# First attention scores issued within stage 1, last queries and keys turned in other banks, and two waits of the product stage moved

## The diff under test

The first step's scores are issued between z2 and z3 of the last tile, and the second step's after the first of the last two q and k turns. The row maxima, exponential, reciprocals and scalings of step 0 move into the last turn of stage 1 on their engines; step 0 has probability buffers of its own. The last two tiles' q and k are turned in banks 4 to 7. The spatial weights are turned ahead of the last turn. The waits of a's and d's first gate pair for `ya_ready` and `conv_done` move from the start of the pair to its block p11.

```diff
+        first_prob = [RY[:, 1024 * u:1024 * u + 1024] for u in range(2)]
+        qk_late = [PS[:, 4 + 2 * s:6 + 2 * s, :].rearrange("p a (b n) -> p (a b) n", n=P) for s in range(2)]
...
 # GpSimd, last turn
                     power(ln_cols(1, s)[:, 7:8], 1, var_ready, n0 + 3 if ahead else 3 * t + 4 - s)
+                    if s and not ahead:
+                        scale(steps[0])
                     pool.wait_ge(v_normed, t + 1)
...
 # ScalarE
                     if s == 1 and group is not None:
                         modulate(i + 1, 0, group)
+                    if s == 1 and group is None:
+                        exp(steps[0])
                     act.wait_ge(z3_done, t + 1)
...
             turn(PROMPT_PAIRS, None)
-            for s in range(2):
-                keep_qk(PAIRS - 1, s)
+            keep_qk(PAIRS - 1, 0, qk_late)
+            scale(steps[0])
+            keep_qk(PAIRS - 1, 1, qk_late)
...
 # VectorE
                     if ahead:
                         ln_x_apply(s, t + 1, n0 + 2, False)
+                    elif s:
+                        row_max(steps[0])
...
+                    if s and not ahead:
+                        for u in range(2):
+                            invert(steps[0], u)
                     dve.wait_ge(v_gelu_ready, t + 1)
...
-            turn(PAIRS - 1, False)
-            own.settle()
             dve.wait_ge(ws_turned, 1)
             dve.tensor_copy(wsT, ws_ps).then_inc(ws_turned, 1)
+            turn(PAIRS - 1, False)
+            own.settle()
...
 # TensorE
+                        if s == 1 and not more and dst is z2:
+                            scores(steps[0])
...
-            turn(PAIRS - 1, False)
-            for s in range(2):
-                turn_qk(PAIRS - 1, s, False)
             pe.wait_ge(ws_in_sem, 16)
             for g in range(4):
                 last = pe.transpose(ws_ps[:, g, :], ws_in[:, g, :], ident[:, :])
             last.then_inc(ws_turned, 1)
-            pe.wait_ge(qk_copied, TILES)
+            turn(PAIRS - 1, False)
             pe.wait_ge(z_copied, 2 * TILES)
+            turn_qk(PAIRS - 1, 0, qk_late)
+            scores(steps[1])
             pe.wait_ge(v_gelu_ready, TILES)
+            pe.wait_ge(ws_turned, 2)
+            turn_qk(PAIRS - 1, 1, qk_late)
             pe.wait_ge(h_joined, TILES)
-            pe.wait_ge(ws_turned, 2)
...
-            scores(steps[0])
             for st in steps:
-                if st.n + 1 < STEPS:
+                if st.n and st.n + 1 < STEPS:
                     scores(steps[st.n + 1])
                 turn_prob(st)
...
-                        if not n and name == "p11":
+                        if name == "p11" and pr is FIRST_OF[2]:
                             pe.wait_ge(mod2_rows_copied, 1)
+                        elif name == "p11" and pr is FIRST_OF[0]:
+                            pe.wait_ge(ya_ready, 8)
+                        elif name == "p11" and pr is FIRST_OF[3]:
+                            pe.wait_ge(conv_done, 4)
...
                 if pr is FIRST_OF[0]:
-                    pe.wait_ge(ya_ready, 8)
                     pe.wait_ge(spatial_used, TILES)
-                if pr is FIRST_OF[3]:
-                    pe.wait_ge(conv_done, 4)
                 pair(pr)
```

More of the change, by code:

```diff
@@ L426, in cols, with prob @@
                 return slice(self.tile * P, self.tile * P + P)
+            def prob(self, u):
+                return (prob[self.n % 2][u] if self.n else first_prob[u])[:, 0:self.keys]
         steps = [Step(n) for n in range(STEPS)]
@@ L610, in power, with scale @@
                 pool.tensor_tensor(cols, cols, half[:, 0:n], ALU.pow).then_inc(rstd_ready, 1)
+            def scale(st):
+                v = st.n % 2
+                pool.wait_ge(inverse_ready, 2 * st.n + 1)
+                pool.tensor_scalar(st.prob(0), st.prob(0), inverse[:, 2 * v:2 * v + 1], None, ALU.mult).then_inc(scaled_by_pool, 1)
             def turn(i, ahead, front=False):
@@ L653, in _ @@
             turn(PAIRS - 1, False)
[L655 to L659, removed]
+            for st in steps[1:]:
+                scale(st)
             for g, w in enumerate(WINDOWS):
@@ L801, in modulate, with keep_qk, exp, scale @@
                 last.then_inc(h_tile_ready, 1)
-            def keep_qk(i, s):
+            def keep_qk(i, s, turned=tp):
                 act.wait_ge(qk_turned, 2 * i + s + 1)
-                act.activation(qT[:, :, ds(i * 256 + s * P, P)], tp[s][:, 0:4, :], ACT.Copy)
-                act.activation(kT[:, :, ds(i * 256 + s * P, P)], tp[s][:, 4:6, :], ACT.Copy).then_inc(qk_copied, 1)
+                act.activation(qT[:, :, ds(i * 256 + s * P, P)], turned[s][:, 0:4, :], ACT.Copy)
+                act.activation(kT[:, :, ds(i * 256 + s * P, P)], turned[s][:, 4:6, :], ACT.Copy).then_inc(qk_copied, 1)
+            def exp(st):
+                v = st.n % 2
+                for u in range(2):
+                    act.wait_ge(score_max_ready, 2 * st.n + u + 1)
+                    if st.n >= 2:
+                        act.wait_ge(prob_turned, 2 * halves[st.n - 1])
+                    act.activation(st.prob(u), score_ps[u][:, 0:st.keys], ACT.Exp,
+                                   bias=small[:, u:u + 1], scale=HD ** -0.5,
+                                   accum_out=sums[:, 2 * v + u:2 * v + u + 1]).then_inc(exp_done, 1)
+            def scale(st):
+                v = st.n % 2
+                act.wait_ge(inverse_ready, 2 * st.n + 2)
+                p = st.prob(1)
+                act.activation(p, p, ACT.Copy, scale=inverse[:, 2 * v + 1:2 * v + 2]).then_inc(scaled_by_act, 1)
             def turn(i, group):
@@ L850, in copy_turned @@
                                    PS[:, bank, 0:nb * P].rearrange("p (b n) -> p b n", n=P), ACT.Copy).then_inc(probT_by_act, 1)
[L852 to L866, removed]
             def keep_part(chunk):
@@ L876, in _ @@
             act.wait_ge(qk_rotated, TILES)
[L877 to L882, removed]
+            for st in steps[1:]:
+                before = steps[st.n - 1]
+                copy_turned(before)
+                for chunk in before.chunks[:1]:
+                    keep_part(chunk)
                 exp(st)
-                if before:
-                    for chunk in before.chunks[1:]:
-                        keep_part(chunk)
+                for chunk in before.chunks[1:]:
+                    keep_part(chunk)
                 scale(st)
@@ L1048, in _, with row_max, invert @@
             dve.tensor_scalar(modT[:, 8:16, :], modT[:, 8:16, :], 1.0, None, ALU.add).then_inc(mod_ready, 1)
+            def row_max(st):
+                for q, at in enumerate(st.pieces):
+                    dve.wait_ge(scores_done, pieces[st.n] + q + 1)
+                    for u in range(2):
+                        found = small[:, 4 + 2 * u + q:5 + 2 * u + q]
+                        own.did(dve.tensor_reduce(found, score_ps[u][:, at:at + min(512, st.keys)], AX.X, ALU.max))
+                        if q + 1 == len(st.pieces):
+                            own.settle()
+                            dve.tensor_scalar(small[:, u:u + 1], found, small[:, 4 + 2 * u:5 + 2 * u], -HD ** -0.5, ALU.max, ALU.mult).then_inc(score_max_ready, 1)
+            def invert(st, u):
+                at = 2 * (st.n % 2) + u
+                dve.wait_ge(exp_done, 2 * st.n + u + 1)
+                dve.reciprocal(inverse[:, at:at + 1], sums[:, at:at + 1]).then_inc(inverse_ready, 1)
             def turn(i, ahead):
@@ L1111, in _ @@
                 own.leave(PAIRS - 2)
+            dve.wait_ge(ws_turned, 1)
+            dve.tensor_copy(wsT, ws_ps).then_inc(ws_turned, 1)
             turn(PAIRS - 1, False)
             own.settle()
-            dve.wait_ge(ws_turned, 1)
-            dve.tensor_copy(wsT, ws_ps).then_inc(ws_turned, 1)
             dve.wait_ge(qk_turned, TILES)
@@ L1165, in out @@
                 dve.tensor_copy(y0[:, st.y_k, st.cols()], o_ps).then_inc(y_c_ready, 1)
-            for st in steps:
+            for st in steps[1:]:
                 row_max(st)
-                before = steps[st.n - 1] if st.n else None
-                if before:
-                    copy_turned(before, 0)
+                before = steps[st.n - 1]
+                copy_turned(before, 0)
                 invert(st, 0)
-                if before:
-                    for f in range(1, before.half):
-                        copy_turned(before, f)
+                for f in range(1, before.half):
+                    copy_turned(before, f)
                 invert(st, 1)
@@ L1579, in _, with scores, turn_qk @@
                     summed(lambda j: mod_ps[:, 4 * (m - 1) + j, :], part_sb[(m - 1) % 2]).then_inc(mod_summed, 1)
-            def turn_qk(i, s, more=True):
+            def scores(st):
+                if st.n:
+                    pe.wait_ge(exp_done, 2 * st.n)
+                else:
+                    pe.wait_ge(qk_copied, T_PROMPT // P)
+                for at in range(0, st.keys, 512):
```

(22 more changed lines are left out.)

## The computation

```python
h = _ln(x) * (1 + sc1) + sh1
z = jnp.dot(h, w_in[l])
ya = _spatial_gating(z[..., OFF_A:OFF_B], ...)    # u, v
yb = _multiscale_pool(z[..., OFF_B:OFF_C], ...)
yc = _attention(z[..., OFF_C:OFF_D], ...)         # q, k: RMS norm and rotary; softmax per 128 queries
yd = _short_conv(z[..., OFF_D:OFF_G], ...)        # bg * conv3(cg * xd)
gates = sigmoid(z[..., OFF_G:]).reshape(B, T, 4, D_MODEL)
merged = (gates[:, :, 0] * dot(ya, p_a) + gates[:, :, 1] * dot(yb, p_b)
          + gates[:, :, 2] * dot(yc, p_c) + gates[:, :, 3] * dot(yd, p_d))
y = jnp.dot(merged, w_o[l])                       # then LayerNorm and a 16-expert layer
```

## Baseline

| | before |
|---|---|
| time, median of 3 | 2708.53 us |
| profiled execution, its own time | 2707.89 us |
| span of that profile | 2706.0 us |
| TensorE busy (PE) | 2549.1 us, 94% |
| VectorE (DVE) | 910.7 us, 34% |
| ScalarE (ACT) | 430.0 us, 16% |
| GpSimd (POOL) | 407.5 us, 15% |
| mean granted TensorE clock | 0.972 |
| chain that ended last: PE / POOL / DVE / DMA / ACT | 87 / 4 / 3 / 2 / 2% |

### Profiler output for the unedited kernel

How to read it: one execution, slowest core, us unless ns; L and a number is a source line. 1 busy time by engine, 2 the same in 40 slices (tenths; PEclk the granted TensorE clock), 3 DMA queues, 4 the chain that set the end, 5 groups by cost and what they waited for, 6 DMA issues and landing times.

```text
span 2706.0 us, 33061 instructions
## 1 busy us (share of the span) xinstructions
PE 2549.1 (94%) x13492; PEld 1826.0 (67%) x13492; DVE 910.7 (34%) x1687; ACT 430.0 (16%) x809; POOL 407.5 (15%) x510
## 2 busy tenths in 40 slices
PE   6998999999999999989999999749999999999993
PEld 3554666677777777767777754348788878887882
DVE  2556775322333323533223247740000000000004
ACT  1234775100100000000010002100000000000003
POOL 1333443000044000000000012101111111111102
PEclk8998999999999999999999999869999999999997
DMA  7002004201010101111021042437876787778754
GB/s 260 24 16 78 1 2 157 86 24 39 16 53 26 39 24 32 44 27 47 24 63 47 8 180 101 164 122 253 275 269 241 247 281 267 242 247 281 258 196 165
DMA packets 217053, 333.15 MB, mean 123 GB/s; under 512 B 7024, under 2 KB 97424, under 8 KB 216960
## 3 DMA queue, kind: packets, MB, share of 16 engines
q1 hardware_dynamic: 208912, 309.88, 33.6%
q0 software_dynamic: 8048, 21.97, 3.2%
HBM read 305.58 MB, written 26.25 MB: 123 GB/s over the span
## 4 chain that ended last, share of the span: by engine, by line
PE 87%; POOL 4%; DVE 3%; DMA 2%; ACT 2%; issue 1%; SPq 0%; POOLq 0%; ACTq 0%; DVEq 0%
PE PS L1701 39%; PE PS L1886 21%; PE PS L1906 8%; PE PS L1603 6%; PE PS L1790 5%; POOL RT L659 3%; PE PS L1899 2%; DMA R<-in_w_ada_dram 2%; ACT RT L858 1%; PE PS L1654 1%; PE PS L1863 1%; DVE top_i L1442 0%; PE PS L1549 0%; DVE RT L1445 0%; DVE RT L1440 0%
## 5 line engine op out<-in xcount | busy, mean ns | idle before, releaser
L1886 PE MATMUL PS<-RQ,R 128*128 128x160 f32 x3072 | 428.4, 299 | 0.0
L1886 PEld LDWEIGHTS PS<-RQ,R 128*128 128x128 f32 x3072 | 421.6, 190 | 0.0
L1701 PE MATMUL PS<-R,RW 128*128 128x320 f32 x1040 | 289.1, 435 | 8.9 <-DVE RY L1290 8.9
L1701 PE MATMUL PS<-RQ,RT 128*128 128x320 f32 x1040 | 287.0, 432 | 0.0
L1701 PEld LDWEIGHTS PS<-R,RW 128*128 128x128 f32 x1040 | 198.5, 191 | 91.7 <-DVE RY L1290 9.4
L1701 PEld LDWEIGHTS PS<-RQ,RT 128*128 128x128 f32 x1040 | 197.2, 190 | 81.7 <-issue 0.2
L1906 PE MATMUL PS<-R,RQ 128*128 128x512 f32 x512 | 224.0, 595 | 0.0
L1475 DVE TENSOR_TENSOR RQ<-RQ,PS 128x160 f32<-128x160 f32 x128 | 41.1, 321 | 517.8 <-ACT RQ L969 517.8
L1701 PE MATMUL PS<-RY,RT 128*128 128x320 f32 x768 | 212.6, 432 | 0.0
L1701 PEld LDWEIGHTS PS<-RY,RT 128*128 128x128 f32 x768 | 145.9, 190 | 60.8
L1603 PE MATMUL PS<-R,RW 128*128 128x512 f32 (+1 forms) x480 | 177.0, 527 | 3.5 <-ACT RW L798 3.5
(11 more groups left out here) (248 smaller groups left out, 2546.9 us busy)
## 6 DMA issues: line engine op xcount, KB each, us to landing
R<-in_e_w_dram SPq DMA_DIRECT2D x80, 2048.0 KB, 10.7
RV<-in_e_w_dram SPq DMA_DIRECT2D x16, 2048.0 KB, 7.9
RW<-in_w_in_dram SPq DMA_DIRECT2D x39, 512.0 KB, 4.0
R<-in_w_ada_dram SPq DMA_DIRECT2D x16, 1024.0 KB, 7.9
RT<-in_w_in_dram SPq DMA_DIRECT2D x13, 512.0 KB, 5.2
RT<-in_p_all_dram SPq DMA_DIRECT2D x24, 256.0 KB, 3.3
RY<-in_x_dram SPq DMA_DIRECT2D x10, 512.0 KB, 4.2
R<-in_x_dram SPq DMA_DIRECT2D x10, 512.0 KB, 3.3
```

Of the source, the lines that this page charges most:

```text
L1701: last = pe.matmul(dst[:, h, :], a[:, k, :], b[:, k, HN * h:HN * h + HN], start=k == 0, stop=k == KH - 1)
L1886: last = pe.matmul(ab_ps[j % 2][:, m, :], w_half[c][:, k, (j % 4) * P:(j % 4 + 1) * P], xgT[:, k, :], start=k == 0, stop=k == KD - 1)
```

## Forecast, written ahead of the run

TensorE was taken to wait at the seam and for the convolution, and to bound nearly everything after each. 2708.5 - 11.1 (convolution) - 6.4 (seam) = 2691.0 us, range 2686.0 to 2697.0.

## On the chip

The edit saved 0.7% of the run time.

The changed kernel takes 2689.44 us (median of six runs, 2687.74 to 2690.9), the kernel before 2708.34 us beside it (2708.01 to 2709.03): 18.9 us less. The ratio is 0.993, with a 95% interval from 0.9917 to 0.9943. The profiled execution took 2690.6 us, with a span of 2688.8 us.

What follows compares the result with a forecast made beforehand.

Steps and rivals of the forecast that it cites:

- The wait, 8.87 us: At d's first gate pair: TensorE's idle time for VectorE's convolution goes, hidden under three earlier blocks; gain 8.9 us.
- The half clock behind the wait: At d's first gate pair: the first matmuls after the idle time no longer run at half clock; gain 2.2 us.
- Step 0 beside the last product: At the seam between stage 1 and attention: earlier row maxima and scaling start the third scores near 244.3, against 251.14 us.
- The row maxima delayed the end of the rotation: At the seam, on VectorE: reductions and scalings put first make the rotation end near 232.8 and not 231.6 us.
- The second load of the exponential's table: At the seam: an added table load of 1.28 us, expected on the path to the second exponential.
- The slow clock: At the seam: a slow clock after TensorE's short idle stretches may take back half a microsecond.
- The forecast's way to a slower kernel: Convolution's delay returns at the next full bank; inserted scores, transposes and two table loads cost about 5 us: 2713 us; slower, 0.02.

## Afterwards

### Why the prediction was right, and where its terms were off

The forecast was 2691.0 us, from a gain of 11.1 us at the convolution and of 6.4 us at the seam between stage 1 and attention. The measured time is 2689.44 us. The main cause was the one forecast: TensorE no longer waits for VectorE's convolution at the start of the first gate pair of branch d, the short convolution. With that wait alone moved, the kernel took 2696.01 us against 2709.22, and in the traces the stage of the pairs shrank by 11.43 us, the same as in the full change.

**The wait, 8.87 us: right.** The pair's first three blocks don't read the convolution, and take 13 us; in the changed kernel the convolution ended 3.9 us before the block that reads it. No later wait took its place, as VectorE had made the pair's weight sums already and the banks were free.

**The half clock behind the wait, forecast at 2.2 us: right.** Before, TensorE stood idle for 8.87 us and then worked at a granted clock of 0.50, which is 1.2 GHz. Where throwaway products kept it at work through the same wait, its real products started at the same point at 1.00, 2.4 GHz, and the stage was 2.29 us shorter. So the half clock was the idle time's doing, and not that of the transfers at that time.

**Step 0 beside the last product, a gain of 6.8 us at the third scores, from 251.14 to 244.3 us: mis-sized.** Counted from stage 1's first product, the third scores came 8.34 us earlier. The row maxima delayed the end of the rotation by 0.3 us where 1.2 us were charged: its first multiply had taken 1.63 us beside a copy on GpSimd, and now that it began later, with the copy nearly over, it took 0.93 us. The second load of the exponential's table was on the path as forecast (1.28 us, between the copies and the second exponential).

**The slow clock, charged with half a microsecond: this step failed.** In the changed kernel the transposes of step 0 took 3.50 us and the third scores 2.93 us, and the next step began 7.52 us after them and not 6.07: 1.45 us lost behind the third scores alone, and 2.3 us in the profile of the same kernel with the convolution's wait put back. With the idle stretches half filled with throwaway products, those two took 2.03 and 1.99 us, the step 6.07 us, and the fourth scores came 1.9 us earlier. The slow clock thus cost about 1.9 us, 0.45 us of it ahead of the third scores. It was luck that the sum came out: 1.5 us too little gain at the third scores and about 1.1 us too little loss behind them nearly cancelled, and up to the pairs the seam gave 6.7 us in the two traces, against the 6.4 forecast (its two terms make 6.3). With the wait put back alone the kernel took 7.1 us less than before.

**What the gain at the seam came from.** With step 0's work behind the last turn again, but the other banks and the new order of the turns kept, 4.0 of the 8.34 us at the third scores stayed, and the kernel took 4.6 us more than the changed one (3.7 us, each taken against its own runs of the kernel before). The prediction credited all of it to the earlier row maxima. At the third scores about half is due to the order, as the first scores no longer wait for the last q and k turn and the spatial weights' copy; up to the pairs it is 2.4 of the 6.7 us. A part of the gain is the clock's: the first and second scores, which stood behind idle stretches of 1.66 and 4.71 us before and took 3.79 and 3.78 us, now run among other products and take 1.99 us each. How much of the gain that part is was not measured by itself.

**What was not forecast** were two shifts that don't belong to the change: 2.0 us more ahead of stage 1 in the profile of the changed kernel, and 1.1 us less in the first expert, both by the clock of the moment. The forecast's way to a slower kernel, a full bank or four small costs on the path at once, did not come about. The other moved wait, of a's first gate pair, made no difference: neither trace has TensorE waiting there.

### What to carry to other kernels

Put a wait at the first instruction that reads the data, not at the start of the group that holds it: the work in between costs nothing, and here it hid 9 us. Price an idle stretch of TensorE with the slow products behind it, which added 2.4 us to a wait of 8.9. Where a serial chain ends a stage, look for a first step that needs only early data, and expect that a part of what it wins is lost to the clock, since the chain still leaves TensorE idle.

### What the runs showed of the hardware

The throwaway products held TensorE's clock at 1.00 through the seam. The granted clock of the seam in the two kernels:

```profile
238.00:242.00 4.00, 3.28 (x16) 3.13 (x16) 2.53 (x6) 2.03 (x3) 3.38 (x5) 0.61 1.10 348
...
245.00:248.00 3.00, 3.00 (x10) 0.98 (x10) 1.50 (x3) 1.14 (x1) 1.81 (x1) 0.62 1.12 335
```

```profile
238.00:242.00 4.00, 3.15 (x18) 2.49 (x17) 1.52 (x4) 3.87 (x6) 2.12 (x2) 1.00 1.10 348
...
245.00:248.00 3.00, 2.96 (x41) 2.43 (x39) 2.38 (x7) 2.97 (x6) 0.84 (x1) 1.00 1.16 248
```

The first two lines are the changed kernel, the last two the one with six throwaway products in each idle stretch. Later, at the last steps of attention, it is the other way round (again two lines of the changed kernel, then two of the other):

```profile
470.00:475.00 5.00, 3.73 (x48) 2.06 (x47) 1.24 (x6) 1.51 (x6) 0.93 (x1) 1.00 1.10 349
475.00:480.00 5.00, 3.59 (x47) 2.41 (x50) 1.96 (x3) 1.22 (x4) 0.00 (x0) 1.00 0.63 199
```

```profile
470.00:475.00 5.00, 4.35 (x40) 2.27 (x40) 0.42 (x1) 1.05 (x3) 0.31 (x1) 0.73 0.88 279
475.00:480.00 5.00, 5.00 (x41) 3.02 (x37) 3.02 (x2) 0.77 (x2) 0.00 (x0) 0.50 0.01 2
```

In the profile with six products the clock fell twice there: behind a wait of 1.76 us at 451.30 us, after which it was back at 1.00 from 460 us, and again from about 472 us, behind waits of 0.81 and 0.53 us. The changed kernel had waits of up to 0.83 us and the same one of 0.53 us in these steps, and stayed at 1.00, so the last wait alone doesn't tell the two apart. With twelve products the clock fell once, behind a wait of 2.13 us, and was back at 1.00 for the end of attention. Whether the throwaway products had a part in the late fall isn't shown.

VectorE takes longer beside GpSimd. Its multiply of 128x640 took 1.63 us beside GpSimd's copy, where the median of the ten tiles is 0.81 us. Its last normalisation of v took 1.35 us beside GpSimd's scaling, against 0.55 us before; it did so in all four profiles in which it began 0.05 us behind that scaling. The Trainium skill, in "SBUF — State Buffer", section "SBUF: two separate sides", calls the port pair that the two engines share an exclusive lock, held for a whole instruction. The first case agrees with it: GpSimd's copy ended 0.96 us after the multiply began, and the multiply 0.67 us after that; in the changed kernel, where only the copy's last 0.25 us lay beside it, the multiply ended 0.68 us after the copy. The second does not: the normalisation, 235.76 to 237.11 us, ended 1.5 us before the scaling that ran beside it, though the profile's times of GpSimd are rough.
